# An encoder block on eight cores: the memory's keys and values between two pairs of the first feed-forward, and its first pair multiplied k by k

## The chip, the cores and the metric

The kernel runs on the 8 cores of one Trainium2 chip, with no exchange between the cores. Each core has its own queue of weights from memory (SP issues it), a TensorE for products (PE in the profile, its weight loads PEld), VectorE (DVE), ScalarE (ACT) and GpSimd (POOL). The metric is the device time of the slowest core in microseconds; smaller is better. Three runs of the kernel before took 614.46 to 616.87 us, with a median of 615.14.

## The reference, cut to what matters

One layer over 512 tokens of width 1024, with a memory of 256 rows that the tokens read once. All in float32.

```python
def rmsnorm(x, g):
    return x * rsqrt(mean(x * x, -1) + 1e-6) * g

h = x + 0.5 * swiglu(rmsnorm(x, g_ffn1), w1_gate, w1_up, w1_down)   # D_FF = 2816
n = rmsnorm(h, g_mix)
q, k, v, f, gate_f, gate_a = split(n @ w_in)
y_f = fourier_mixer(f) @ w_fourier_branch
y_a = gqa_axial_attention(q, k, v, q_gain, k_gain) @ w_attn_branch
h = h + (sigmoid(gate_f) * y_f + sigmoid(gate_a) * y_a) @ w_out

mem_n = rmsnorm(mem, g_mem)                     # the memory: 256 x 1024, no dependence on x
cq, ck, cv = rmsnorm(h, g_cross) @ w_cq, mem_n @ w_ck, mem_n @ w_cv   # 256 columns each
h = h + softmax_attention(cq, ck, cv) @ w_co    # 4 heads of 64

h = h + 0.5 * swiglu(rmsnorm(h, g_ffn2), w2_gate, w2_up, w2_down)
out = rmsnorm(h, g_final)
```

The keys `mem_n @ w_ck` and values `mem_n @ w_cv` depend on the memory alone, so they can be computed at any time before the cross attention.

## The kernel before, in words

Every core computes the first feed-forward, the norm behind it and the keys, values and Fourier inputs for all 512 tokens; queries, gates, outputs, cross attention and the second feed-forward only for its own 64 tokens.

The weights come as one stream of 105 chunks of at most 1 MB (128 x 2048 float32). SP issues them in order into buffers in SBUF: a ring of six, to which `places` adds others when their space comes free. An issue waits until the chunk that last had its buffer is used (`chunk_used`), or, for a buffer's first use, for the semaphore in `SLOT_FREE`, and everything behind it in the stream waits too.

Most chunks up to the Fourier inputs, and those of `ck` and `cv`, are **split**: ACT copies the chunk to a rounded high part (`w_hi`, made by `hi_through`), DVE subtracts it and leaves the low part in the chunk's place (`w_lo`, by `lo_through`), and `product` makes three matmuls of each product: high by high, high by low, low by high. So a split chunk needs ACT, then DVE, before PE may use it; the semaphores are `hi_made` and `lo_made`. The other chunks (the *units*) are used as they are, with the core's 64 tokens as the stationary operand.

The first feed-forward runs over eleven pairs j of chunks (gate and up, 256 columns each), six in its first half and five in its second, with the down products of a half behind its pairs. In a pair PE accumulates gate in `ps_a` and up in `ps_b` (48 matmuls of 512 columns each); DVE scales each by the tokens' row factor into `gate_t` and `up_t`, ACT makes silu, DVE the product, then ACT and DVE split it into `ff_hi` and `ff_lo`. Each engine's order is the order of its own program text: on DVE the split of the next pair's chunks stands between these steps (`lo_through(c + 2)`, `lo_through(c + 3)`).

For the first pair, chunk 0 and x are loaded in alternating quarters, and `project_new` multiplies chunk 0 k by k as they land; chunk 1 is loaded whole behind them and multiplied by `project`, with the row sum of the first norm (`sum_rows`) in its middle. POOL squares and adds half of x for this norm, ACT and DVE the other half.

The memory is loaded twice, on ACT's queue: `mem_early` behind the first feed-forward, which POOL squares and adds for its norm, and `mem` later, which POOL multiplies by the gain and the norm's factor and splits into `mem_hi` and `mem_lo`. The keys (`ck0`, `ck1`, 0.5 MB each) and values (`cv`, 1 MB) stand late in the stream. On PE their four parts (`memory_keys`, `memory_values`; 24 matmuls of 256 columns each) are put between the output projection and the cross attention, where PE would wait for other engines. POOL also does the rotary products of the head norms behind the first feed-forward (`head_norm` on DVE, `head_stat` on PE), and DVE's split of `f0` follows the second of these norms.

The parts of the late stage are combined by `combine`, which turns the two halves of a unit onto the 64 tokens once ACT has copied them out (`unit_out`).

## Time and profile before

| | |
|---|---|
| median of 3 runs (lowest to highest) | 615.14 us (614.46 to 616.87) |
| the profiled execution's own time | 616.61 us |
| its span on the slowest core (core 2) | 614.8 us |
| spans of the eight cores | 607.0 to 614.8 us |
| busy in the span: PE, DVE, ACT, POOL | 584.5, 255.8, 181.1, 60.4 us |
| moved by the queues | 106.63 MB, mean 173 GB/s |
| chain that ended last: PE, DMA, DVE | 86%, 6%, 4% |

The profile is one execution, on the core that took longest. PE is busy for 95% of the span, but that is a mean over stages: in the first 370 us the queue is busy a few tenths of the time, in the last 150 us it is nearly always busy. So the stages are looked at one by one.

### The profile page before, as it was taken

How to read it: one execution, taken by the hardware profiler on the slowest of the kernel's cores; microseconds unless marked ns; L12 is line 12 of the kernel's file. 1: busy time of each engine (PE TensorE's matmuls, PEld its weight loads, DVE VectorE, ACT ScalarE, POOL GpSimd, SP SyncE). 2: the span in 40 equal slices, each digit the busy share in tenths (PEclk: the TensorE clock that was granted, in tenths of full speed). 3: DMA queues.
4: the chain of work that ended last, by engine and by line, in shares of the span. 5: the costliest groups of instructions: out<-in, count | busy, mean ns of one | idle time of the engine just before them, and what ended most of it. 6: DMA issues, size and time to landing. Idle time of an engine off the chain costs nothing.

```text
span 614.8 us, 7172 instructions; the slowest of 8 cores (607.0 to 614.8 us)
## 1 busy us (share of the span) xinstructions
PE 584.5 (95%) x3082; PEld 452.9 (74%) x3082; DVE 255.8 (42%) x283; ACT 181.1 (29%) x224; POOL 60.4 (10%) x47
## 2 busy tenths in 40 slices
PE   3899999999999999999999999996999998899996
PEld 2688888888888888888888888575895467766632
DVE  4863535254333224425336534588643223212201
ACT  3642313223112112313115323535534332300010
POOL 4100000000000000000000001098003800000000
PEclk9999999999999999999999999997999998899999
DMA  8951323122333321312113336983819999999993
GB/s 205 322 190 69 136 70 102 52 65 90 102 138 111 113 118 69 138 43 85 44 58 113 138 136 196 323 306 101 286 57 261 291 277 345 340 337 313 330 337 129
DMA packets 17888, 106.63 MB, mean 173 GB/s; under 512 B 2368, under 2 KB 2880, under 8 KB 7360
## 3 DMA queue, kind: packets, MB, share of 16 engines
q1 hardware_dynamic: 16992, 103.39, 51.9%
q10 hardware_dynamic: 864, 2.78, 1.5%
q8 instruction: 24, 0.39, 0.3%
q14 instruction: 8, 0.07, 0.0%
HBM read 105.90 MB, written 0.26 MB: 173 GB/s over the span
## 4 chain that ended last, share of the span: by engine, by line
PE 86%; DMA 6%; DVE 4%; ACT 1%; SPq 1%; issue 1%; DVEq 0%; ACTq 0%
PE ps_b L1337 13%; PE ps_a L354 9%; PE ps_a L356 9%; PE ps_a L355 9%; PE ps_b L354 7%; PE ps_b L356 7%; PE ps_b L355 6%; DMA raw<-stream 6%; PE ps_d L356 4%; PE ps_d L354 4%; PE ps_d L355 4%; PE ps_d L1357 3%; PE ps_c L356 3%; PE ps_c L354 3%; PE ps_c L355 3%; DVE w_lo L860 1%
## 5 line engine op out<-in xcount | busy, mean ns | idle before, releaser
L860 DVE TENSOR_TENSOR w_lo<-raw,w_hi 128x2048 fp32r<-128x2048 f32 (+4 forms) x48 | 92.2, 1930 | 12.7 <-ACT w_hi L529 12.7
L529 ACT ACTIVATE w_hi<-raw 128x2048 fp32r<-128x2048 f32 (+4 forms) x48 | 75.7, 1585 | 52.6 <-PE ps_d L356 24.5
L354 PE MATMUL ps_a<-x_hi,w_hi 128*128 128x512 f32 x192 | 76.3, 397 | 11.3 <-DVE x_lo L877 11.3
L355 PE MATMUL ps_a<-x_lo,w_hi 128*128 128x512 f32 x192 | 75.7, 394 | 0.0
L356 PE MATMUL ps_a<-x_hi,w_lo 128*128 128x512 f32 x192 | 75.5, 393 | 0.0
L354 PE MATMUL ps_b<-x_hi,w_hi 128*128 128x512 f32 x176 | 69.0, 392 | 0.5 <-DVE w_lo L860 0.5
L355 PE MATMUL ps_b<-x_lo,w_hi 128*128 128x512 f32 x176 | 68.5, 389 | 0.0
L356 PE MATMUL ps_b<-x_hi,w_lo 128*128 128x512 f32 x176 | 68.5, 389 | 0.0
L1337 PE MATMUL ps_b<-raw,scaled 128*64 128x256 f32 (+1 forms) x400 | 51.9, 409 | 0.0
L354 PEld LDWEIGHTS ps_a<-x_hi,w_hi 128*128 128x128 f32 x192 | 36.6, 191 | 19.5 <-issue 11.9
L860 DVE TENSOR_TENSOR up_t<-ps_b,row_factor 128x1024 f32<-128x1024 f32 x11 | 13.5, 1225 | 76.5 <-PE ps_b L356 76.5
L355 PEld LDWEIGHTS ps_a<-x_lo,w_hi 128*128 128x128 f32 x192 | 36.6, 191 | 7.9 <-issue 0.2
L356 PEld LDWEIGHTS ps_a<-x_hi,w_lo 128*128 128x128 f32 x192 | 36.6, 191 | 7.7
L1337 PEld LDWEIGHTS ps_b<-raw,scaled 128*64 128x64 f32 x400 | 30.6, 140 | 14.4 <-issue 4.0
L529 ACT ACTIVATE ff_hi<-up_t 128x1024 fp32r<-128x1024 f32 x11 | 11.7, 1063 | 94.0 <-DVE up_t L860 94.0
L354 PEld LDWEIGHTS ps_b<-x_hi,w_hi 128*128 128x128 f32 x176 | 33.0, 188 | 7.9 <-DVE w_lo L860 0.9
L355 PEld LDWEIGHTS ps_b<-x_lo,w_hi 128*128 128x128 f32 x176 | 33.0, 188 | 7.1 <-issue 0.2
L356 PEld LDWEIGHTS ps_b<-x_hi,w_lo 128*128 128x128 f32 x176 | 33.0, 188 | 6.9
L443 POOL COPY h_own<-h 128x512 f32<-128x512 f32 x1 | 1.1, 1064 | 357.0 <-DVE h L971 357.0
L571 ACT ACTIVATE silu_t<-gate_t 128x1024 f32<-128x1024 f32 x11 | 11.7, 1061 | 81.8 <-DVE gate_t L860 81.8
L860 DVE TENSOR_TENSOR gate_t<-ps_a,row_factor 128x1024 f32<-128x1024 f32 x11 | 13.5, 1225 | 52.0 <-PE ps_a L356 51.9
L1357 PEld LDWEIGHTS ps_d<-pair_ident,unit_sb 128*128 128x128 f32 x220 | 27.0, 193 | 10.9 <-issue 8.7
(212 smaller groups left out, 960.7 us busy)
## 6 DMA issues: line engine op xcount, KB each, us to landing
raw<-stream SPq DMA_DIRECT2D x80, 1024.0 KB, 16.9
raw<-stream SPq DMA_DIRECT2D x8, 768.0 KB, 4.9
raw<-stream SPq DMA_DIRECT2D x8, 640.0 KB, 4.2
raw<-stream SPq DMA_DIRECT2D x8, 512.0 KB, 24.5
h<-xT SPq DMA_DIRECT2D x4, 512.0 KB, 10.8
raw<-stream SPq DMA_DIRECT2D x4, 256.0 KB, 9.2
mem_early<-memT ACTq DMA_DIRECT2D x1, 1024.0 KB, 19.9
mem<-memT ACTq DMA_DIRECT2D x1, 1024.0 KB, 10.6
```

Source lines behind the costliest of these rows:

```text
L354: nc.tensor.matmul(out, a[0], b[0], start=start, stop=False)
L355: nc.tensor.matmul(out, a[0], b[1], start=False, stop=False)
L356: return nc.tensor.matmul(out, a[1], b[0], start=False, stop=stop)
L443: nc.gpsimd.tensor_copy(h_own[:, :, :], h[:, :, 0:OWN]).then_inc(S["h_own_kept"], 1)
L529: return nc.scalar.activation(out, in_, ACT.Copy, scale=scale)
L571: nc.scalar.activation(silu_t[:, :, :], gate_t[:, :, :], ACT.Silu).then_inc(S["silu"], 1)
L860: return nc.vector.tensor_tensor(out, a, b, op)
L1337: last = nc.tensor.matmul(unit_bank(u)[(LOW, HIGH)[k % 2], col0:col0 + width], stack[:, k, :], raw[SLOT[c]][:, s], start=k < 2, stop=k >= ...
L1357: last = nc.tensor.matmul(turned_bank(u)[:, i * OWN:(i + 1) * OWN], unit_sb[u % 2][:, i * P:(i + 1) * P], pair_ident[:, :], start=True, st ...
```

## The change

It does two things.

**The first pair as one.** The chunks of gate 0 and up 0 are both loaded in quarters, in turn with x: a quarter of chunk 0, of x, of chunk 1. `first_pair_by_k` runs over k outermost and multiplies both chunks for each k, gate into `ps_a` and up into `ps_b`; the row sum stands behind it. Pair 1 goes to `ps_c` and `ps_d`. POOL no longer squares x; ACT and DVE do all eight tiles, and the row sum uses another bank.

**The memory inside the first feed-forward.** `ck`, `cv` and the memory itself are three split chunks of the stream behind pair 2 (`MEM_AFTER`). POOL squares and adds the memory when it lands. ACT scales the memory by its gain as it makes the high part (eight copies), DVE does the same for the low part (eight operations). `memory()` on PE makes all keys and values in one go into `ps_c` and, for the statistics, `ps_d`; the norm's factor is applied afterwards, to the keys as they are copied out, and to the values by a column that two transposes make. The second load of the memory and all of its work on POOL go. In the late stage the fillers on PE go, one piece of the output projection moves ahead of a `combine`, and the buffers that `places` adds are ordered anew.

The core of the diff:

```diff
+MEM_AFTER = 2
...
+        if _j == MEM_AFTER:
+            _chunks("ck", (D_TILES, COLS))
+            _chunks("cv", (D_TILES, COLS))
+            _chunks("mem", (D_TILES, COLS))
...
-_chunks("ck0", (D_TILES, P))
...
-_chunks("ck1", (D_TILES, P))
...
-_chunks("cv", (D_TILES, COLS))
...
-SLOT, BEFORE = places(RING, {FIRST["gf0"]: 3, FIRST["yf0"]: 1, FIRST["ck0"]: 2, FIRST["out"] + 3: 2,
-                             FIRST["cq"]: 1, FIRST["ffn2_0"] + 13: 4})
+SLOT, BEFORE = places(RING, {FIRST["gf0"]: 3, FIRST["yf0"]: 1, FIRST["out"]: 5, FIRST["co0"]: 1,
+                             FIRST["co1"]: 2, FIRST["ffn2_0"] + 1: 1})
...
+            return ps_c if j == 1 else ps_a
+
+        def up_bank(j):
+            return ps_d if j == 1 else ps_b
...
                 s = slice(QUARTER * p, QUARTER * (p + 1))
                 sp.dma_start(raw[0][:, s], stream[0, :, s]).then_inc(first_loaded[p], 16)
                 sp.dma_start(h[:, 2 * p:2 * p + 2, :], xT[:, 2 * p:2 * p + 2, :]).then_inc(x_loaded[p], 16)
-            load(1)
+                sp.dma_start(raw[1][:, s], stream[1, :, s]).then_inc(second_loaded[p], 16)
             load(2)
+            load(3)
...
+            c = FIRST["mem"]
+            mem = raw[SLOT[c]][:, :].rearrange("p (k t) -> p k t", t=MEM_LEN)
+            pool.wait_ge(raw_loaded[SLOT[c]], 16 * (USE[c] - (SLOT[c] < 2)))
+            tt(mem_sq[:, :, :], mem, mem, ALU.mult).then_inc(S["mem_squared"], 1)
+            for n, half in enumerate((4, 2, 1)):
+                pool.wait_ge(S["mem_squared"], n + 1)
+                tt(mem_sq[:, 0:half, :], mem_sq[:, 0:half, :], mem_sq[:, half:2 * half, :], ALU.add)\
+                    .then_inc(S["mem_squared" if half > 1 else "mem_sum"], 1)
...
-            pool.wait_ge(S["mem_early_loaded"], 16)
-            tt(mem_sq[:, :, :], mem_early[:, :, :], mem_early[:, :, :], ALU.mult).then_inc(S["mem_squared"], 1)
...
-            pool.wait_ge(S["mem_loaded"], 16)
-            tt(mem[:, :, :], mem[:, :, :], gain[:, G_MEM, :].unsqueeze(2).to_broadcast([P, D_TILES, MEM_LEN]),
-               ALU.mult).then_inc(S["mem_gained"], 1)
...
-                tt(mem_lo[:, s, :], mem[:, s, :], bits(mem_hi[:, s, :]), ALU.subtract).then_inc(S["mem_lo"], 1)
...
+                if d % 2 == 0:
+                    act.wait_ge(second_loaded[q], 16)
+                    copy(w_hi[1][:, s], raw[1][:, s]).then_inc(second_hi if q < 3 else S["hi_made"], 1)
...
-            hi_through(2)
+                if d == 3:
+                    hi_through(2)
             act.preload_act_table(ACT.Abs_reciprocal_sqrt)
             root(0)
             act.preload_act_table(ACT.Silu)
+            hi_through(3)
...
+                    if j == MEM_AFTER:
+                        hi_through(FIRST["mem"])
...
+                    if j == MEM_AFTER:
+                        act.preload_act_table(ACT.Abs_reciprocal_sqrt)
+                        act.wait_ge(S["mem_neg_half"], 1)
+                        nc.scalar.activation(mem_rsq[:, :], mem_neg_half[:, :], ACT.Abs_reciprocal_sqrt, scale=-2.0)\
+                            .then_inc(S["mem_root"], 1)
+                        act.preload_act_table(ACT.Silu)
+                        hi_through(FIRST["mem"] + 2)
...
-            act.dma_start(mem_early[:, :, :], memT).then_inc(S["mem_early_loaded"], 16)
...
-            act.dma_start(mem[:, :, :], memT).then_inc(S["mem_loaded"], 16)
...
+                    if n == FIRST["mem"]:
+                        dve.wait_ge(S["mem_squared"], 1)
+                        for k in range(D_TILES):
+                            s = slice(k * COLS, (k + 1) * COLS)
+                            last = nc.vector.scalar_tensor_tensor(
+                                w_lo[SLOT[n]][:, s], raw[SLOT[n]][:, s], gain[:, G_MEM, k:k + 1],
+                                bits(w_hi[HI_SLOT[n]][:, s]), ALU.mult, ALU.subtract)
+                        last.then_inc(S["lo_made"], 1)
...
+                    dve.wait_ge(*((second_hi, q + 1) if q < 3 else (S["hi_made"], 2)))
+                    minus(w_lo[1][:, s], raw[1][:, s], w_hi[1][:, s]).then_inc(second_lo if q < 3 else S["lo_made"], 1)
...
+            for d in range(D_TILES):
                 add_squares(d, 0)
-            dve.wait_ge(S["pool_summed"], len(POOL_TILES))
...
-            tt(square_sum[:, :], square_sum[:, :], pool_sum[:, :], ALU.add).then_inc(S["n_summed"], 1)
-            lo_through(2)
+                if d == 3:
+                    lo_through(2)
...
+            lo_through(3)
...
+                    if j == MEM_AFTER:
+                        lo_through(FIRST["mem"])
...
+                        refine(mem_rsq[:, :], mem_rsq[:, :], mem_neg_half[:, :], mem_newton[:, :], S["mem_root"],
...
+                        lo_through(FIRST["mem"] + 1)
+                        dve.wait_ge(S["chunk_used"], FIRST["ck"] + 1)
+                        tt(memory_k[:, :, :], ps_c[:, 0, :].rearrange("p (m t) -> p m t", t=MEM_LEN),
+                           wide(mem_rsq[:, :]), ALU.mult).then_inc(S["memory_k"], 1)
+                        lo_through(FIRST["mem"] + 2)
...
+            def first_pair_by_k():
...
                 for k in range(D_TILES):
...
+                    for m in range(2):
+                        last = product(ps_a[:, m, :], weight(0, k, m), x_part(k), k == 0, k == D_TILES - 1)
...
+                    pe.wait_ge(*((second_lo, k // 2 + 1) if k < 6 else lo_ready(1)))
+                    for m in range(2):
+                        last = product(ps_b[:, m, :], weight(1, k, m), x_part(k), k == 0, k == D_TILES - 1)
...
+            def memory():
+
+                pe.wait_ge(S["mem_sum"], 1)
+                pe.wait_ge(S["up_out"], 2)
+                nc.tensor.matmul(mem_stat_bank, ones[:, :], mem_sq[:, 0, :], start=True, stop=True)\
+                    .then_inc(S["mem_stat"], 1)
+                ck, cv, c = FIRST["ck"], FIRST["cv"], FIRST["mem"]
+                pe.wait_ge(*lo_ready(c))
+                for m in range(2):
+                    for k in range(D_TILES):
+                        last = product(ps_c[:, 0, m * MEM_LEN:(m + 1) * MEM_LEN], weight(ck, k, m), columns(c, k),
+                                       k == 0, k == D_TILES - 1)
+                last.then_inc(S["chunk_used"], 1)
+                for m in range(2):
+                    for k in range(D_TILES):
...
+                last.then_inc(S["chunk_used"], 2)
+                pe.wait_ge(S["mem_factor"], 1)
+                pe.wait_ge(S["consts_loaded"], 48)
+                for m in range(2):
+                    last = nc.tensor.transpose(mem_turn_bank[:, m * P:(m + 1) * P], mem_rsq[:, m * P:(m + 1) * P],
+                                               ident[:, :])
+                last.then_inc(S["mem_turned"], 1)
...
                     if j == 0:
-                        project_new(ps_a, c, 0)
-                        project(ps_b, c + 1, lambda: sum_rows(0))
+                        first_pair_by_k()
+                        sum_rows(0)
+                    elif j == 1:
+                        project(ps_c, c)
+                        pe.wait_ge(S["n_neg_half"], 1)
+                        project(ps_d, c + 1)
                     else:
-                        pe.wait_ge(S["gate_out"], j)
+                        pe.wait_ge(S["gate_out"], j - (j == 2))
                         project(ps_a, c)
-                        pe.wait_ge(S["up_out"], j)
+                        pe.wait_ge(S["up_out"], j - (j == 2))
                         project(ps_b, c + 1)
+                    if j == MEM_AFTER:
+                        memory()
...
-            def memory_keys(m, k_range):
...
-            memory_keys(0, range(D_TILES))
+            piece(U["out0"], 0, [("merged", 1, 0)])
             combine(U["ya1"])
-            for i in range(2):
-                piece(U["out0"], i, [("merged", 1, 0), ("merged", 2, 4)])
-                piece(U["out1"], i)
+            piece(U["out1"], 0)
+            piece(U["out0"], 1, [("merged", 2, 4)])
+            piece(U["out1"], 1)
             combine(U["out0"])
             combine(U["out1"])
-            pe.wait_ge(S["memory_k"], 1)
-            memory_keys(1, range(0, 8))
             own_stat("cross", 0)
             piece(U["cq"], 0, [("own_gained", 1, 0)])
             own_stat("cross", 1)
             piece(U["cq"], 1, [("own_gained", 2, 4)])
-            memory_values(0, range(4))
             combine(U["cq"])
-            memory_values(0, range(4, D_TILES))
-            pe.wait_ge(S["memory_k"], 2)
             pe.wait_ge(*taken_at(U["cq"]))
             for t in range(2):
                 last = nc.tensor.matmul(c_score_bank[:, t, :], memory_q[:, t, :, :], memory_k[:, t, :],
                                         start=True, stop=True)
...
-            memory_values(1, range(D_TILES))
```

What this does to the order on the engines. On DVE, around pair 2 of the first feed-forward, before (`w_lo_161` and `w_lo_162` are the chunks of pair 3):

```order
L860 TENSOR_TENSOR gate_t<-ps_a,row_factor 128x1024 [waits chunk_used]
L860 TENSOR_TENSOR w_lo_161<-raw_142,w_hi_140 128x2048 [waits hi_made]
L860 TENSOR_TENSOR up_t<-ps_b,row_factor 128x1024 [waits ff_lo,chunk_used]
L860 TENSOR_TENSOR up_t<-up_t,silu_t 128x1024 [waits up_out,silu]
L860 TENSOR_TENSOR w_lo_162<-raw_143,w_hi_141 128x2048 [waits hi_made]
L860 TENSOR_TENSOR ff_lo<-up_t,ff_hi 128x1024 [waits ff_hi]
```

The same place after; `w_lo_158`, `w_lo_159` and `w_lo_160` are `ck`, `cv` and the memory:

```order
L824 TENSOR_TENSOR gate_t<-ps_a,row_factor 128x1024 [waits chunk_used]
L824 TENSOR_TENSOR w_lo_158<-raw_139,w_hi_137 128x2048 [waits hi_made]
L824 TENSOR_TENSOR up_t<-ps_b,row_factor 128x1024 [waits ff_lo,chunk_used]
L824 TENSOR_TENSOR up_t<-up_t,gate_t 128x1024 [waits up_out,silu]
L824 TENSOR_TENSOR w_lo_159<-raw_140,w_hi_138 128x2048 [waits hi_made]
L840 SCALAR_TENSOR_TENSOR w_lo_160<-raw_141,gain,w_hi_135 128x256 [waits mem_squared,hi_made]
L840 SCALAR_TENSOR_TENSOR w_lo_160<-raw_141,gain,w_hi_135 128x256 x7
L824 TENSOR_TENSOR ff_lo<-up_t,ff_hi 128x1024 [waits ff_hi]
```

The splits beside pair 2's steps are now those of `ck` and `cv`, and eight operations on the memory stand ahead of `ff_lo`.

On PE, at the end of pair 2's up projection, before; the last rows begin pair 3's gate projection:

```order
L355 MATMUL ps_b<-x_lo,w_hi_139 128x512
L356 MATMUL ps_b<-x_hi,w_lo_166 128x512
L354 MATMUL ps_a<-x_hi,w_hi_140 128x512 [waits lo_made,gate_out]
L355 MATMUL ps_a<-x_lo,w_hi_140 128x512
L356 MATMUL ps_a<-x_hi,w_lo_161 128x512
```

After; `L1294` is the sum of the memory's squares, the rows from `L350` on the first of the keys:

```order
L351 MATMUL ps_b<-x_lo,w_hi_136 128x512
L352 MATMUL ps_b<-x_hi,w_lo_163 128x512
L1294 MATMUL ps_d<-mem_sq,ones 128x256 [waits up_out,mem_sum]
L350 MATMUL ps_c<-w_hi_135,w_hi_137 128x256 [waits lo_made]
L351 MATMUL ps_c<-w_lo_160,w_hi_137 128x256
L352 MATMUL ps_c<-w_hi_135,w_lo_158 128x256
```

The keys stand between pair 2 and pair 3, and wait for `lo_made` of the memory.

On PE, in the cross attention, before: the second piece of the query's projection (`scaled`), values (`mem_hi` as the moving operand's partner), the query's turn (`pair_ident`), more values, the scores (`memory_k`), values:

```order
L1337 MATMUL ps_b<-raw_156,scaled 64x256 [waits own_gained,raw_loaded14]
L1337 MATMUL ps_b<-raw_156,scaled 64x256 x3
L354 MATMUL ps_a<-w_hi_138,mem_hi 128x256 [waits lo_made]
...
L356 MATMUL ps_a<-w_hi_138,mem_lo 128x256
L1357 MATMUL ps_d<-pair_ident,unit_sb_75 128x64 [waits taken,unit_out]
L1357 MATMUL ps_d<-pair_ident,unit_sb_75 128x64
L354 MATMUL ps_a<-w_hi_138,mem_hi 128x256 [waits lo_made]
...
L356 MATMUL ps_a<-w_hi_138,mem_lo 128x256
L1581 MATMUL ps_c<-memory_k,memory_q 128x256 [waits taken,memory_k]
L1581 MATMUL ps_c<-memory_k,memory_q 128x256
L354 MATMUL ps_a<-w_hi_138,mem_hi 128x256 [waits lo_made]
```

After; the last rows turn the probabilities:

```order
L1373 MATMUL ps_b<-raw_153,scaled 64x256 [waits own_gained,raw_loaded14]
L1373 MATMUL ps_b<-raw_153,scaled 64x256 x3
L1393 MATMUL ps_d<-pair_ident,unit_sb_76 128x64 [waits taken,unit_out]
L1393 MATMUL ps_d<-pair_ident,unit_sb_76 128x64
L1584 MATMUL ps_c<-memory_k,memory_q 128x256 [waits taken]
L1584 MATMUL ps_c<-memory_k,memory_q 128x256
L1590 MATMUL ps_a<-ident,c_probs 128x128 [waits c_scaled]
L1590 MATMUL ps_a<-ident,c_probs 128x128
```

The turn now follows its projection, and the scores follow the turn.

## Rows read from the trace of the kernel before

**Rows 1.** Page: the span, and the 40 slices' DMA share in tenths and GB/s:
```profile
span 614.8 us, 7172 instructions; the slowest of 8 cores (607.0 to 614.8 us)
...
DMA  8951323122333321312113336983819999999993
...
GB/s 205 322 190 69 136 70 102 52 65 90 102 138 111 113 118 69 138 43 85 44 58 113 138 136 196 323 306 101 286 57 261 291 277 345 340 337 313 330 337 129
```

**Rows 2.** Stretches: length, busy PE, PEld, DVE, ACT, POOL, clock, DMA share, GB/s:
```profile
420.00:460.00 40.00, 39.06 (x287) 35.57 (x288) 25.07 (x40) 19.19 (x41) 7.94 (x7) 0.95 0.39 132
...
460.00:606.00 146.00, 138.90 (x964) 87.78 (x963) 32.29 (x71) 33.58 (x65) 18.50 (x15) 0.98 0.97 310
```

**Rows 3.** Timeline of the start (start, us, engine line op): PE, ACT, DVE:
```profile
9.84 0.77 PE L354 MATMUL ps_a<-x_hi,w_hi 128*128 128x512 f32 x1 [9.84 <-DVE x_lo L877]
...
19.25 0.47 PE L354 MATMUL ps_a<-x_hi,w_hi 128*128 128x512 f32 x1 [1.42 <-DVE x_lo L877]
...
25.43 0.50 PE L354 MATMUL ps_b<-x_hi,w_hi 128*128 128x512 f32 x1 [0.46 <-DVE w_lo L860]
...
21.14 1.92 ACT L529 ACTIVATE w_hi<-raw 128x2048 fp32r<-128x2048 f32 x1 [1.99 <-DMA raw<-stream]
...
37.55 1.23 DVE L860 TENSOR_TENSOR up_t<-ps_b,row_factor 128x1024 f32<-128x1024 f32 x1 [0.62 <-PE ps_b L356]
```

**Rows 4.** Timeline, DVE: pair 2 of the first feed-forward; a 128x256 subtraction:
```profile
81.07 1.23 DVE L860 TENSOR_TENSOR up_t<-ps_b,row_factor 128x1024 f32<-128x1024 f32 x1 [7.46 <-PE ps_b L356]
...
85.75 1.22 DVE L860 TENSOR_TENSOR ff_lo<-up_t,ff_hi 128x1024 fp32r<-128x1024 f32 x1
...
425.24 0.88 DVE L1009 SCALAR_TENSOR_TENSOR v_lo<-ps_a,token_factor,v_hi 128x256 fp32r<-128x256 f32 x2
```

**Rows 5.** Timeline, PE: around one half of the keys; after the wait for f0:
```profile
491.56 0.39 PE L354 MATMUL ps_a<-mem_hi,w_hi 128*128 128x256 f32 x1
...
494.52 1.00 PE L1357 MATMUL ps_d<-pair_ident,unit_sb 128*128 128x64 f32 x8
...
420.92 0.55 PE L354 MATMUL ps_a<-w_hi,x_hi 128*128 128x256 f32 x1 [6.18 <-DVE w_lo L860]
...
424.25 0.28 PE L354 MATMUL ps_a<-w_hi,x_hi 128*128 128x256 f32 x1
```

**Rows 6.** Timeline, DVE: head norms, and the split of f0:
```profile
397.81 1.22 DVE L860 TENSOR_TENSOR head_c<-head_c,head_a 128x1024 f32<-128x1024 f32 x1
...
401.57 2.00 DVE L991 SCALAR_TENSOR_TENSOR head_b<-head_c,head_b 128x1024 f32<-128x1024 f32 x1
...
403.61 3.29 DVE L995 SCALAR_TENSOR_TENSOR head_a<-kq,head_gain,head_b 128x1024 f32<-128x1024 f32 x1
...
411.80 2.73 DVE L991 SCALAR_TENSOR_TENSOR head_b<-head_c,head_b 128x512 f32<-128x512 f32 x1
...
418.27 2.51 DVE L860 TENSOR_TENSOR w_lo<-raw,w_hi 128x2048 fp32r<-128x2048 f32 x1
```

**Rows 7.** Timeline, POOL: squares of the memory, and a rope product:
```profile
398.14 4.36 POOL L421 TENSOR_TENSOR mem_sq<-mem_early 128x2048 f32<-128x2048 f32 x1 [18.77 <-DMA mem_early<-memT]
...
402.57 6.30 POOL L421 TENSOR_TENSOR mem_sq<-mem_sq 128x1024 f32<-128x1024 f32 x3
...
411.17 2.81 POOL L421 TENSOR_TENSOR head_c<-head_c,rope_sin 128x1024 f32<-128x1024 f32 x1
```

**Rows 8.** Timeline of the cross attention (ACT, DVE, PE) and of the last product:
```profile
511.07 0.47 ACT L529 ACTIVATE unit_sb<-ps_b,own_factor 128x256 f32<-128x256 f32 x1 [0.93 <-DVE own_factor L1172]
...
516.06 0.71 PE L1357 MATMUL ps_d<-pair_ident,unit_sb 128*128 128x64 f32 x4
...
516.81 0.61 DVE L1191 TENSOR_SCALAR memory_q<-ps_d 64x128 f32<-64x128 f32 x2 [3.53 <-PE ps_d L1357]
...
518.10 1.03 PE L1581 MATMUL ps_c<-memory_k,memory_q 128*128 128x256 f32 x4
...
594.22 1.94 PE L1337 MATMUL ps_b<-raw,ff_own 128*64 128x512 f32 x8 [1.45 <-DMA raw<-stream]
```

More of the change, by code:

```diff
@@ L1412, in _ @@
             half_by_token("v", 1, S["v_full"])
-            pe.wait_ge(S["mem_sum"], 1)
-            nc.tensor.matmul(mem_stat_bank, ones[:, :], mem_sq[:, 0, :], start=True, stop=True).then_inc(S["mem_stat"], 1)
             def position_transform():
@@ L1709 @@
     nc = _bacc.Bacc("TRN2", target_bir_lowering=False, num_devices=CORES)
[L1710 removed]
+    order = ["xT", "stream", "gains", "head_gains", "rope", "channel_dft", "position_dft", "identity",
              "pair_identity"]
```

279 lines of the change are left out of this document (113 added, 166 removed).

## Prediction, made before the change was run

> **What bounds the kernel now.** I read the page first, then the stretches, then single engines in time order. The slices show a DMA share of a few tenths up to about 370 us and nearly full from about 461 us on [rows 1]: two kernels in one. In the first feed-forward TensorE is the wall; it has a whole pair of projections of work ahead and its chunks lie ready. From 460 to 606 us the queue moves 310 GB/s at a share of 0.97, while PE is busy 138.90 of 146 us [rows 2]: both are near their limit, and the last product still waits 1.45 us for its weights [rows 8]. So an instruction added to PE ahead of 460 us costs its whole time, and work taken out behind 460 us gives the smaller of what it takes off the queue and off PE. Between them, at 414 to 421 us, PE waits 6.18 us for DVE's split of f0 [rows 5]; that stretch is worth what DVE ends earlier. The sums are made on the profiled run, 616.6 us with a span of 614.8 [rows 1], and the change is then set on the median, 615.1, which is 1.5 lower.
>
> **1. The start: -2.5 us (0 to -3.2).** Before, chunk 0 is multiplied k by k as it lands, then chunk 1 whole. PE begins at 9.84, waits 1.42 us for x_lo at 19.25 and 0.46 for chunk 1 at 25.43 [rows 3]. Chunk 1 had arrived by 21.14, when ACT could split it. The pair is done when DVE takes up_t at 37.55. After, the same 4 MB are loaded in turn (a quarter of chunk 0, of x, of chunk 1), so every k that arrives brings four products' weights instead of two, and PE has twice the work per arrival. The two waits (1.88) go, POOL's squares no longer run beside DVE, and the row sum moves behind the pair. Against that, x's later quarters stand one to three 256-KB loads later; PE needs each only after the k before it of both chunks. I take 1.88 and about a third of the 1.8 us between 19.25 and 21.14 in which PE worked for want of anything better in short steps: 2.5. The ends: nothing, if the later x makes the waits again, and 3.2, if PE never waits from 9.84 on. ACT and DVE now do all eight squares and sums; nothing waits for the sum before the pair's matmuls are through. Pair 1 goes to ps_c and ps_d, so no matmul waits for the row factor.
>
> **2. The memory inside the feed-forward: +21.4 us (20 to 23).** Three terms. (a) Arithmetic: 96 matmuls of 128x256. One half of the keys, 24 of them, took 494.52 - 491.56 = 2.96 us before [rows 5], so 4 x 2.96 = 11.8 with the sum and two transposes left out, 12.0 with them. (b) A new wait. The order shows that on PE the keys stand right behind the up projection of pair 2 and wait for the memory's low part, and that on DVE this low part stands behind up_t, the product and the split of cv, and up_t itself waits for that up projection's end. So PE runs empty while DVE does them. In the same place before, from up_t at 81.07 to ff_lo at 85.75 it is 4.68 us for exactly up_t, product and one split [rows 4]; PE did not wait then, as its next chunk had been split earlier. To this come eight 128x256 subtractions; two such took 0.88 [rows 4], so 3.5. The wait is 8.2, less 0.3 as the sum of squares runs in it: 7.9. Nothing is behind on PE that could be done first: its queue is in order, and down products, the next gate and up all stand after the keys. (c) After a stop of 6.18 us PE ran at the lower of its two levels: 15 matmuls took 424.25 - 420.92 = 3.33 us, against 1.8 at the pitch of the keys [rows 5]. The same after this stop: 1.5. Sum 12.0 + 7.9 + 1.5 = 21.4. ACT's eight scaled copies, the newton steps and the write-out of keys and values lie beside PE's next pair, whose 96 matmuls are twice as wide as the 12.0 us of (a); the ring takes three chunks more, but even at 205 GB/s [rows 1] a chunk lands in 5.1 us, half of what PE works on one. Queued behind DVE's new waits are ff_lo of pair 2 and the splits of the next two chunks, due a chunk later. The ends are 20 (a clock that holds) and 23 (the rival on POOL's squares, below).
>
> **3. The middle: -4.4 us (-2.0 to -7.5).** Before, POOL squares and adds the memory from 398.14 to 408.9 [rows 7], and in that time DVE's head norm crawls: a 128x1024 multiplication took 1.22 just before, a 128x1024 one 3.29 inside, a 128x512 one 2.73 beside the rope product [rows 6]. POOL's first rope product could start only when the adds were done. After, these squares are gone from here. At 1.22 each, the operations of 2.00 and 3.29 [rows 6] give back 2.85, so the first head norm ends at 404.05; POOL, which had its adds until 408.87, begins the rope there, 4.8 earlier. The second norm waits for DVE first and then runs beside the rope, as before. The split of f0, which ends at 420.78 (418.27 + 2.51 [rows 6]), so moves by between 2.85 and 4.8; I take 4.4, near the end that POOL sets, since POOL's and DVE's operations there took turns. PE's wait of 6.18 shrinks to 1.8. The bound -7.5 is the whole wait and the 1.5 of low clock behind it, less a hand-over; the bound -2.0 is less than the first norm's 2.85, if the second collides worse.
>
> The Trainium skill, "SBUF — State Buffer", section "Who interferes with whom", says that a VectorE instruction with two SBUF inputs contends with a GpSimd one that reads SBUF, and that whoever issues first holds the shared pair for the whole instruction. By this rule the row agrees: the 2.73 us operation ends at 414.53, 0.55 after POOL's 2.81 us product that began at 411.17 [rows 6, 7]. The same rule speaks against the change at the memory's new place, the rival on POOL's squares below.
>
> **4. The late stage: -10.1 us (-9.1 to -12.1).** Out of this stretch go ck0, ck1 and cv (2 MiB) and the second load of the memory (1 MiB): 3.146 MB. At 310 GB/s [rows 2] that is 10.1 us; at 345 and 261, the quickest and the slowest of the full slices [rows 1], 9.1 and 12.1. PE gives as much: the first half of the keys 2.96, the second half about 3.0, the turn of cq at 516.06 instead of 511.54, when ACT had it ready, 4.5, and the scores 0.7 sooner after memory_q's 0.61 at 516.81 [rows 5, 8]: 11.2. The remaining values' matmuls ran while ACT and DVE did the softmax, so they hide there. The smaller of the two, the queue's 10.1, sets the end. The queue begins this stretch when f1 is used, which moves with PE, so terms 1 to 3 carry over whole.
>
> The Trainium skill, "HBM Reference", section "Specifications (TRN2)", gives some 358 GB/s as a core's share when both cores of a pair stream; this term would be an estimate of 8.8 us by it. The trace's stretch shows 310 [rows 2], and the sum goes by that.
>
> **Sum.** -2.5 + 21.4 - 4.4 - 10.1 = +4.4: 621.0 on the profiled run, **619.5** on the median. The change moves 11.8 us of arithmetic from a stage where it was half hidden to one where PE is the wall, and adds a stop there. About half a per cent (3.1 us: 612.1 to 618.2) is what a measurement of this kernel can tell from no change.
>
> **The rivals.** *The late gains are at their large ends.* Term 3 at -7.5 (DVE free, f0 never late) and term 4 at -12.1, if the bytes leave the slow slices of 461 to 507 us: 615.1 - 2.5 + 21.4 - 7.5 - 12.1 = 614.4. For it speaks that the removed chunks were near that stretch; against, that PE's own chain gives 11.2 only. No change.
>
> *POOL's squares hold DVE.* They start when the memory lands, close to the time when DVE should split the gate chunk of pair 2. If POOL's 4.36 us [rows 7] go first, that split ends up to 4.4 later; about 3 of it I take as covered by the chunk that PE still has in hand, an estimate, and PE waits 1.5: 621.0. The rows cannot tell which comes first.
>
> *The gains stay out.* The start gives nothing, the middle 2.0, the late stage 9.1, and POOL holds DVE: 615.1 + 22.9 - 2.0 - 9.1 = 626.9. This is what happens if the later x brings PE's waits back and the second head norm meets the rope anyway.
>
> *Faster: the stream's rate rises.* The slices of 461 to 507 us moved 261 to 291 GB/s, 12.7 MB in 46.1 us, the later ones up to 345 [rows 1]. If the 9.6 MB that remain there ran at 345, they would take 27.8 us, and term 4 would be -18.3: 611.3. It decides from the point at which PE too could follow: its idle time in the stretch is 7.1 us [rows 2] and the memory's matmuls in it 11.8, 18.9 together, so no wait may remain. Against it: the share stands at 9 tenths in these slices already, so the queue had no gaps to fill.
>
> That the new wait isn't there I give no chance of its own: by the order it follows from up_t's own wait.
>
> **How the numbers follow.** Forecast 0.38, large ends 0.25, POOL's squares 0.16, gains out 0.12, the rate 0.09. The range, 613.5 to 624.5, takes in the forecast, POOL's squares and most of the large ends; it leaves out the rate and the worst of the gains that stay out, about 2 in 10. Faster by over 0.5%: the rate and little else, 0.1. Within 0.5%: the large ends and the low edge of the forecast, 0.3. Slower: the rest, 0.6.
>
> **What would show it.** Start: PE without the two waits, up_t of pair 0 taken at about 34 to 35 us. Memory: a stop of about 8 us on PE behind the up projection of pair 2, released by DVE's low part, then 96 matmuls, the first 15 or so at the low clock. Middle: DVE's head norm at 1.2 us per 128x1024 operation, PE's wait for f0 under 3 us. Late: cq's turn right behind ACT's copy, the last landing about 10 us sooner after f1 is used. I am wrong if the stop is below 5 us, if PE waits elsewhere in the feed-forward, or if the last stage shrinks by less than 9 or more than 12.

## The result, and the profile after

| | before | after |
|---|---|---|
| median (lowest to highest) | 615.37 us (614.46 to 616.87) | 627.84 us (627.59 to 630.94) |
| profiled execution, span of its slowest core | 616.61, 614.8 us | 627.65, 625.9 us |
| spans of the eight cores | 607.0 to 614.8 us | 622.8 to 625.9 us |
| read from memory | 105.90 MB | 104.85 MB |

The changed kernel is slower: the ratio is 1.0208 [1.0183, 1.0232]. The forecast was 619.5, and the range, 613.5 to 624.5, misses the median by 3.3 us. Where cores of one half of the chip ran at a lower granted clock than the others throughout, the run is left out, or only its other cores are read.

To see where the 12.5 us arose I cut the span at four instructions that both kernels have: DVE takes `up_t` of pair 2, DVE takes `up_t` of pair 10, the first product of q (`x_own` on PE), the first scores of the attention (`k_both` on PE). Each figure is the mean over the eight cores of the profiled execution, from the starts of these instructions in each core's timeline:

| stretch | before | after | difference | predicted |
|---|---|---|---|---|
| start to `up_t` of pair 2 | 80.6 | 78.6 | -2.0 | -2.5 |
| to `up_t` of pair 10: holds the memory | 239.4 | 261.4 | +22.0 | +21.4 |
| to the first product of q: holds k | 66.1 | 72.9 | **+6.8** | **0** |
| to the first scores: holds head norms and f0 | 41.7 | 38.1 | -3.6 | -4.4 |
| to the end | 183.6 | 173.6 | -10.0 | -10.1 |
| sum: mean span | 611.3 | 624.5 | +13.2 | +4.4 |

Four terms are within 0.8 us. The third stretch, in which I predicted nothing, holds 6.8 of the 8.8 us of the miss. The prediction was made on the slowest core; between the slowest cores (core 2 before, core 1 after) the same cuts give -2.6, +21.8, +7.6, -4.9 and -10.9, together +11.1. The page of after, as in [rows 1]: span, granted clock, DMA share, GB/s:

```profile
span 625.9 us, 7180 instructions; the slowest of 8 cores (622.8 to 625.9 us)
...
PEclk9999979999999999999999999799999999799998
DMA  7963126322334332221212245776592999999991
GB/s 187 319 207 127 68 68 201 89 63 58 94 102 135 130 129 77 92 110 46 81 43 84 85 144 185 220 215 212 160 267 86 287 286 328 340 344 339 340 332 67
```

The memory's chunks show in the seventh slice, 201 GB/s for 102, far below the 340 that the queue moves later. Three slices have a clock of 7 tenths, from 78, 391 and 532 us on: the predicted stop, and two places to look at.

The start, as in [rows 3] (timelines: start us, us, engine, line, operation, and in brackets the idle time before it and what ended it), PE, then DVE:

```profile
7.73 0.77 PE L350 MATMUL ps_a<-x_hi,w_hi 128*128 128x512 f32 x1 [7.73 <-DVE x_lo L850]
...
33.52 1.13 PE L1252 MATMUL ps_d<-square_sum,ones 128*128 128x512 f32 x2 [1.68 <-DVE square_sum L824]
...
44.82 1.22 DVE L824 TENSOR_TENSOR up_t<-ps_b,row_factor 128x1024 f32<-128x1024 f32 x1
```

The waits at 19.25 and 25.43 are gone. Such waits took 0.97 to 2.79 us on the eight cores before, 2.06 in the mean, and none of them is left after. That PE begins 2.1 earlier here is a difference between the two cores shown: over the eight, PE begins at 9.26 in the mean before and at 9.33 after. The squares that ACT and DVE now make alone are late: PE waits 1.68 us for the row sum on this core, 0.75 and 2.29 on two others, and DVE takes `up_t` of pair 0 at 44.82, not 37.55. The second costs nothing, since pair 1 goes to other banks.

The memory, as in [rows 4, 5]: DVE around pair 2, POOL, PE.

```profile
50.77 5.50 DVE L824 TENSOR_TENSOR w_lo<-raw,w_hi 128x2048 fp32r<-128x2048 f32 x1
56.47 1.23 DVE L824 TENSOR_TENSOR up_t<-ps_d,row_factor 128x1024 f32<-128x1024 f32 x1 [0.20 <-PE ps_d L352]
...
78.50 1.23 DVE L824 TENSOR_TENSOR up_t<-ps_b,row_factor 128x1024 f32<-128x1024 f32 x1 [7.46 <-PE ps_b L352]
79.83 1.23 DVE L824 TENSOR_TENSOR up_t<-up_t,gate_t 128x1024 f32<-128x1024 f32 x1
80.97 2.29 DVE L824 TENSOR_TENSOR w_lo<-raw,w_hi 128x2048 fp32r<-128x2048 f32 x1
83.17 3.25 DVE L840 SCALAR_TENSOR_TENSOR w_lo<-raw,gain,w_hi 128x256 fp32r<-128x256 f32 x8
```
```profile
50.52 3.60 POOL L421 TENSOR_TENSOR mem_sq<-raw 128x2048 f32<-128x2048 f32 x1 [49.03 <-DMA raw<-stream]
54.20 9.31 POOL L421 TENSOR_TENSOR mem_sq<-mem_sq 128x1024 f32<-128x1024 f32 x3
```
```profile
78.30 0.59 PE L1294 MATMUL ps_d<-mem_sq,ones 128*128 128x256 f32 x2
86.48 0.58 PE L350 MATMUL ps_c<-w_hi,w_hi 128*128 128x256 f32 x1 [7.58 <-DVE w_lo L840]
...
90.48 0.36 PE L350 MATMUL ps_c<-w_hi,w_hi 128*128 128x256 f32 x1
90.68 0.28 PE L351 MATMUL ps_c<-w_lo,w_hi 128*128 128x256 f32 x1
```

The predicted stop stands where it was expected: 7.58 us, 4.67 of it for `up_t`, the product and one split, 3.25 for the eight operations. The stop is 7.58 or 7.59 us on all eight cores. Behind it 18 matmuls take 4.00 us (86.48 to 90.48) at the lower clock level, some 1.9 more than at the later pitch of 0.12. With the arithmetic of 12.0 the terms make 21.5.

The stretch that I had not looked at: the split of the first chunk of k. ACT, DVE and PE before (no wait stands on PE), then after:

```profile
368.09 1.92 ACT L529 ACTIVATE w_hi<-raw 128x2048 fp32r<-128x2048 f32 x1 [4.89 <-PE ps_d L356]
370.04 2.29 DVE L860 TENSOR_TENSOR w_lo<-raw,w_hi 128x2048 fp32r<-128x2048 f32 x1 [4.19 <-ACT w_hi L529]
```
```profile
394.16 1.91 ACT L500 ACTIVATE w_hi<-raw 128x2048 fp32r<-128x2048 f32 x1 [11.68 <-PE ps_d L352]
396.10 2.29 DVE L824 TENSOR_TENSOR w_lo<-raw,w_hi 128x2048 fp32r<-128x2048 f32 x1 [10.98 <-ACT w_hi L500]
398.49 0.77 PE L350 MATMUL ps_a<-x_hi,w_hi 128*128 128x512 f32 x1 [4.43 <-issue]
...
404.60 0.43 PE L352 MATMUL ps_a<-x_hi,w_lo 128*128 128x512 f32 x1
404.87 0.40 PE L350 MATMUL ps_a<-x_hi,w_hi 128*128 128x512 f32 x1
```

ACT waits 11.68 us until PE has finished a product in `ps_d`, the last down product; only then can it make k's high part, DVE the low part, and PE stands for 4.43 us ("issue" means that the view names no releaser; DVE's split ends at 398.39). Then 15 matmuls run at a pitch of 0.43 where the later ones take 0.23, until 404.87: 3.0 us more. Together 7.4; on this core the stretch is 7.6 longer, in the mean of the table 6.8.

The middle, as in [rows 5, 6], DVE and PE:

```profile
428.47 1.22 DVE L988 SCALAR_TENSOR_TENSOR head_b<-head_c,head_b 128x1024 f32<-128x1024 f32 x1
429.72 1.28 DVE L992 SCALAR_TENSOR_TENSOR head_a<-kq,head_gain,head_b 128x1024 f32<-128x1024 f32 x1
...
436.50 2.75 DVE L988 SCALAR_TENSOR_TENSOR head_b<-head_c,head_b 128x512 f32<-128x512 f32 x1
...
440.71 2.84 DVE L824 TENSOR_TENSOR w_lo<-raw,w_hi 128x2048 fp32r<-128x2048 f32 x1
```
```profile
443.69 0.36 PE L350 MATMUL ps_a<-w_hi,x_hi 128*128 128x256 f32 x1 [2.49 <-DVE w_lo L824]
```

The operations of 2.00 and 3.29 now take 1.22 and 1.28; the one beside the rope product, 2.73 before, still takes 2.75. PE's wait for f0 went from 6.18 to 2.49 on these cores; over the eight cores it was 3.14 to 6.19 before, 4.93 in the mean, and is 2.48 to 2.50 after. The late stage, as in [rows 2, 8]: the stretch from f1's use to the last landing, the stretch around the cross attention, and PE in it:

```profile
481.60:615.60 134.00, 127.14 (x867) 75.19 (x865) 27.67 (x68) 29.03 (x59) 1.58 (x2) 0.96 0.96 314
530.00:541.00 11.00, 7.04 (x31) 3.44 (x29) 2.16 (x5) 2.17 (x7) 0.00 (x0) 0.54 1.01 338
```
```profile
527.76 0.66 PE L1393 MATMUL ps_d<-pair_ident,unit_sb 128*128 128x64 f32 x4 [1.17 <-ACT unit_sb L500]
529.12 1.13 PE L1584 MATMUL ps_c<-memory_k,memory_q 128*128 128x256 f32 x4 [0.70 <-DVE memory_q L1179]
532.68 1.12 PE L1590 MATMUL ps_a<-ident,c_probs 128*128 128x128 f32 x4 [2.43 <-DVE c_probs L1189]
534.58 1.97 PE L1597 MATMUL ps_d<-c_pt,memory_v 128*64 128x64 f32 x16 [0.78 <-DVE c_pt L1192]
537.30 3.68 PE L1373 MATMUL ps_b<-raw,co_own 128*64 128x512 f32 x8 [0.75 <-ACT co_own L500]
```

Before, in the same place, PE waited for the split of `cv`, and then made values while the other engines worked:

```profile
513.34 0.58 PE L354 MATMUL ps_a<-w_hi,mem_hi 128*128 128x256 f32 x1 [2.69 <-DVE w_lo L860]
```

The memory's matmuls are out of this stage, and that wait with them. Where they stood PE now waits 1.17, 0.70 and 2.43 us; the other two waits, 0.78 and 0.75, were there before. The granted clock falls to 0.54 in these 11 us.

### The profile page after: what moved, and what is told of

The parts are those of the page before. It is cut to its first block, busy times and chain, and to the rows that moved or that the text cites. A ratio compares the mean times of both kernels' runs of the same rounds, so it can differ in the third digit from the quotient of the medians.

```text
span 625.9 us, 7180 instructions; the slowest of 8 cores (622.8 to 625.9 us)
## 1 busy us (share of the span) xinstructions
PE 589.0 (94%) x3084; PEld 454.8 (73%) x3084; DVE 259.2 (41%) x303; ACT 189.0 (30%) x237; POOL 32.3 (5%) x23
## 3 DMA queue, kind: packets, MB, share of 16 engines
HBM read 104.85 MB, written 0.26 MB: 168 GB/s over the span
## 4 chain that ended last, share of the span: by engine, by line
PE 82%; DMA 6%; DVE 4%; ACT 2%; issue 2%; SPq 1%; POOL 1%; DVEq 0%; ACTq 0%
PE ps_b L1373 12%; PE ps_a L350 8%; PE ps_a L351 7%; PE ps_a L352 7%; PE ps_b L351 5%; PE ps_b L350 5%; PE ps_b L352 5%; DMA raw<-stream 5%; PE ps_c L350 5%; PE ps_c L351 4%; PE ps_c L352 4%; PE ps_d L350 4%; PE ps_d L351 4%; PE ps_d L352 4%; PE ps_d L1393 3%
## 5 line engine op out<-in xcount | busy, mean ns | idle before, releaser
L824 DVE TENSOR_TENSOR w_lo<-raw,w_hi 128x2048 fp32r<-128x2048 f32 (+3 forms) x50 | 95.2, 1913 | 28.6 <-ACT w_hi L500 28.6
L500 ACT ACTIVATE w_hi<-raw 128x2048 fp32r<-128x2048 f32 (+3 forms) x50 | 76.2, 1532 | 66.3 <-PE ps_d L352 31.3
L350 PE MATMUL ps_a<-x_hi,w_hi 128*128 128x512 f32 x176 | 71.1, 404 | 12.2 <-DVE x_lo L850 7.7
L351 PE MATMUL ps_a<-x_lo,w_hi 128*128 128x512 f32 x176 | 70.2, 399 | 0.0
L352 PE MATMUL ps_a<-x_hi,w_lo 128*128 128x512 f32 x176 | 70.0, 398 | 0.0
L350 PE MATMUL ps_b<-x_hi,w_hi 128*128 128x512 f32 x160 | 62.7, 392 | 0.0
L351 PE MATMUL ps_b<-x_lo,w_hi 128*128 128x512 f32 x160 | 62.5, 391 | 0.0
L352 PE MATMUL ps_b<-x_hi,w_lo 128*128 128x512 f32 x160 | 62.5, 391 | 0.0
L350 PEld LDWEIGHTS ps_a<-x_hi,w_hi 128*128 128x128 f32 x176 | 34.0, 193 | 20.2 <-issue 13.1
L824 DVE TENSOR_TENSOR up_t<-ps_b,row_factor 128x1024 f32<-128x1024 f32 x10 | 12.2, 1224 | 68.4 <-PE ps_b L352 68.4
L545 ACT ACTIVATE gate_t<-gate_t 128x1024 f32<-128x1024 f32 x11 | 11.7, 1063 | 82.5 <-DVE gate_t L824 82.5
L350 PEld LDWEIGHTS ps_b<-x_hi,w_hi 128*128 128x128 f32 x160 | 30.3, 190 | 6.4
L350 PE MATMUL ps_c<-ff_hi,w_hi 128*128 128x512 f32 x88 | 34.2, 389 | 0.0
L351 PE MATMUL ps_c<-ff_lo,w_hi 128*128 128x512 f32 x88 | 34.2, 389 | 0.0
## 6 DMA issues: line engine op xcount, KB each, us to landing
rope_cos<-rope ACTq DMA_DIRECT2D x1, 256.0 KB, 10.1
```

What stands on the lines that cost most here:

```text
L350: nc.tensor.matmul(out, a[0], b[0], start=start, stop=False)
L351: nc.tensor.matmul(out, a[0], b[1], start=False, stop=False)
L352: return nc.tensor.matmul(out, a[1], b[0], start=False, stop=stop)
L500: return nc.scalar.activation(out, in_, ACT.Copy, scale=scale)
L545: nc.scalar.activation(gate_t[:, :, :], gate_t[:, :, :], ACT.Silu).then_inc(S["silu"], 1)
L824: return nc.vector.tensor_tensor(out, a, b, op)
```

## The experiments

**The theory (A).** The high parts have four buffers, given out in turn (`n % N_HI` in `HI_SLOT`); k always begins with buffer 0. Before, 38 split chunks stand ahead of k, and buffer 0 was last held by number 36, the first chunk of the last down pair. `ck`, `cv` and the memory make it 41, and buffer 0 is held by number 40, the very last down chunk. So k's split waits for the end of the down products. The rival (B): something else at this place, such as k's chunk landing late, or DVE's queue.

**k's buffer, in the kernel after** (in two runs):

```diff
-HI_SLOT = {c: (n % N_HI if c < FIRST["k"] else (n - NTH_SPLIT[FIRST["k"]]) % TAIL_HI) for c, n in NTH_SPLIT.items()}
+HI_SLOT = {c: (n % N_HI if c < FIRST["k"] else (n - NTH_SPLIT[FIRST["k"]] + 1) % TAIL_HI) for c, n in NTH_SPLIT.items()}
```

> The changed kernel with one edit: the two buffers for high parts that serve from k on are taken in the other order, so that k's high part goes to the buffer of a down chunk that is used some 12 us before the last one. Theory A: what the changed kernel lost between 320 and 412 us is a wait of k's split for the last down chunk, whose buffer it has since three split chunks stand ahead of it; PE's 4.43 us of idle time ahead of k and about 2 us at the low clock behind it go: 627.8 - 6.4 = 621.4 us. Rival B: k's chunk itself comes late through the ring, which has carried three chunks more; then the buffer makes no difference: 627.8 us.

> The changed kernel with the two late buffers for high parts in the other order, once more. Theory A (k's split waited for the last down chunk): 620 to 621.5 us, 6 to 7 below the changed kernel. Rival B (k's chunk comes late): 627.8 us.

The first can be read by some cores alone, at 616.0 to 618.6 us. The second gave one time, 620.75 us (the kernel before on that chip: 613.66); the mean span of its cores is 617.3, against 624.5. By the cuts, the stretch that holds k is 66.1 us again, exactly before's, and every other one is within 0.4 of after's. ACT on core 2 has no wait:

```profile
383.39 1.90 ACT L500 ACTIVATE w_hi<-raw 128x2048 fp32r<-128x2048 f32 x1
```

**The same edit in the kernel before**, where it makes k take the buffer of the last down chunk:

> The kernel before with the same edit, which there does the opposite: k's high part gets the buffer of the last down chunk. Theory A: it gains the wait ahead of k, 4.4 us of idle PE and about 2 us of low clock, with no memory work anywhere near: 615.4 + 6.4 = 621.8 us. Rival B (the wait comes of the longer stream): 615.4 us.

Measured: 618.26 to 618.43, ratio 1.0068 [1.0045, 1.0091]. ACT, then PE:

```profile
374.35 1.91 ACT L529 ACTIVATE w_hi<-raw 128x2048 fp32r<-128x2048 f32 x1 [11.69 <-PE ps_d L356]
```
```profile
378.69 0.77 PE L354 MATMUL ps_a<-x_hi,w_hi 128*128 128x512 f32 x1 [4.43 <-issue]
...
423.60 0.36 PE L354 MATMUL ps_a<-w_hi,x_hi 128*128 128x256 f32 x1 [2.06 <-DVE w_lo L860]
```

The waits of after (11.68, 4.43) appear in the kernel before with no other part of the change, and the stretch is 73.0 us, as after. So A holds and B falls. The time rises by 4.4 (from 613.94, the kernel before on that chip) and not by the 6.8 of the stretch: with PE late, the wait for f0 is 2.06 where it was 4.93 in the mean, and 3.1 are given back in the middle (38.6 for 41.7).

**The memory's split ahead of `up_t`**, to cover the stop:

```diff
+                    if j == MEM_AFTER:
+                        lo_through(FIRST["mem"])
                     dve.wait_ge(S["chunk_used"], c + 2)
...
-                    if j == MEM_AFTER:
-                        lo_through(FIRST["mem"])
```

> The changed kernel with the split of cv and the low part of the memory moved on DVE from behind up_t and the product of pair 2 to ahead of up_t, where DVE waited 7.46 us for PE. Theory: PE's stop of 7.58 us is DVE's order and nothing else, so it goes, and the 1.7 us of low clock behind it: 627.8 - 9.3 = 618.5 us, with the keys starting right behind up. Rival: the stop only moves, as ACT's high part of gate 3 waits for the end of up 2 and stands behind two table loads; then PE waits behind the memory for up to 2 us and more at a low clock: 620 to 622 us.

Measured: 621.42, ratio 1.0116 [1.0072, 1.0159]. On core 7 DVE is done ahead of `up_t`, and PE's keys follow the up projection without a gap:

```profile
76.16 3.26 DVE L840 SCALAR_TENSOR_TENSOR w_lo<-raw,gain,w_hi 128x256 fp32r<-128x256 f32 x8 [0.90 <-ACT w_hi L500]
79.68 1.23 DVE L824 TENSOR_TENSOR up_t<-ps_b,row_factor 128x1024 f32<-128x1024 f32 x1 [0.27 <-PE ps_b L352]
```
```profile
79.72 0.47 PE L350 MATMUL ps_c<-w_hi,w_hi 128*128 128x256 f32 x1
```

The memory's stretch shrinks by 9.8 us, the stop and the low clock behind it; 2.5 come back in the last stretch (176.1 for 173.6). There six of the eight cores stay longer at the lower clock level. Core 0 (span 614.4) and core 3 (618.4), from 530 to 535 us:

```profile
530.00:535.00 5.00, 4.93 (x36) 3.73 (x34) 1.70 (x4) 2.77 (x5) 0.00 (x0) 0.75 1.02 354
```
```profile
530.00:535.00 5.00, 5.00 (x21) 3.39 (x18) 0.85 (x2) 2.90 (x4) 0.00 (x0) 0.50 1.02 356
```

**Both repairs together:**

> Both edits on the changed kernel. Theory: the two losses lie at different places and add: 627.8 - 6.4 - 9.3 = 612.1 us, below the kernel before (615.4) by 0.5%. Rival: past the feed-forward the queue of weights sets the pace, so that an earlier start is partly waited away: 615 us or more.

Measured: 613.71 to 614.45 us, ratio 1.0002 [0.9987, 1.0017]. With both stops gone the change is worth nothing; it is no gain yet.

**Both, and 24 dummy matmuls in the waits of the cross attention:**

```diff
+            def fill(n):
+                for _ in range(n):
+                    nc.tensor.matmul(ps_a[:, 1, 0:P], ones[:, :], ident[:, :], start=True, stop=True)
...
+            fill(5)
             combine(U["cq"])
+            fill(3)
...
+            fill(10)
...
+            fill(3)
...
+            fill(3)
```

The last three stand behind the scores, the turns of the probabilities and the values.

> The kernel with both edits (613.9 us in its undisturbed runs), and 24 matmuls of constants by constants, 128x128, into a bank that nobody reads, put where PE waits in the cross attention: 5 ahead of cq's turn, 3 ahead of the scores, 10 ahead of the probabilities' turn, 3 ahead of the values' product, 3 ahead of co. Theory: without the memory's matmuls in these waits PE runs at the lower level of its clock from the scores to some way into the second feed-forward (granted 0.50 from 515 to 525 us on its core 0, to 530 us on its core 7); with work in the waits it stays at the upper level, and the 4 to 8 us that this costs come back: 607 to 609 us. Rival: the waits themselves set the length of this stage and the clock only shows them; then the extra matmuls cost up to 2 us: 614 to 616 us.

Measured: 606.94 to 610.45, ratio 0.9916 [0.9882, 0.9950]. Its interval lies below that of the two repairs without the dummies and below the kernel before. Core 0 from 515 to 525 us, without the fillers, then with them:

```profile
515.00:525.00 10.00, 6.83 (x29) 3.49 (x29) 1.47 (x4) 2.16 (x8) 0.00 (x0) 0.50 0.99 338
```
```profile
515.00:525.00 10.00, 9.42 (x77) 7.27 (x75) 3.25 (x8) 4.29 (x10) 0.00 (x0) 1.00 1.00 343
```

**The dummy matmuls alone in the kernel after:**

> The changed kernel with the 24 matmuls of constants in the waits of the cross attention and no other edit. Theory: the low clock from about 530 to 541 us goes, and with it 3 to 4 us of the late stage: 624 us. Rival (these stages are set by the waits themselves): 628 to 629 us.

Measured: 624.46 to 627.38, ratio 1.0183 [1.0153, 1.0213], which overlaps the 1.0208 [1.0183, 1.0232] of after, so the times alone do not tell the two apart. By the cuts the last stretch is 171.7 us for 173.6 and every other one within 0.3 of after's: 1.9 won, for 3 to 4 expected. Four cores still show 0.89 from 530 to 545 us.

**Is the end set by the queue or by PE?** My late term came from the queue's bytes. Two kernels load six chunks of the second feed-forward by half, 3.146 MB less, as much as the change takes out of this stage, and so leave half of these weights out:

```diff
+                if c in (FIRST["ffn2_1"], FIRST["ffn2_1"] + 1, FIRST["ffn2_2"], FIRST["ffn2_3"],
+                         FIRST["ffn2_3"] + 1, FIRST["ffn2_4"]):
+                    cols //= 2
```

> The changed kernel with six chunks of the second feed-forward loaded by half, 3.146 MB less in the stage that the queue was taken to bound; the other halves hold old data, so the second feed-forward is computed from wrong weights in part, with every instruction on the engines as it was. Theory Q (the queue sets the end, the prediction's step 4): 9 to 10 us less, 618 us. Theory P (PE's chain sets it, as the last landing is 10 to 15 us ahead of the end and PE waits only 1.0 to 1.8 us behind 540 us): 0 to 1 us less, 627 us.

> The kernel before with the same six chunks loaded by half. Theory Q: 9 to 10 us less, 605 us. Theory P: only the waits of the last products for weights go, 1 to 3 us on the slowest cores: 612 to 614 us, and the 10 us that the change won behind f1 came from PE, not from the queue.

In the kernel after only some cores can be read, at 623.6 to 627.3 us, 625.0 in the mean; the cores of after's four runs took 622.8 to 629.1, 625.2 in the mean. In the kernel before the time is 613.62, ratio 0.9997 [0.9983, 1.0011]. The page's last slices of GB/s and the last product on PE:

```profile
GB/s 193 324 203 72 135 70 103 52 59 97 103 134 111 110 126 70 137 44 68 61 44 100 155 149 171 315 309 134 244 100 211 355 314 301 339 344 343 351 195 17
```
```profile
595.64 4.94 PE L1340 MATMUL ps_b<-raw,ff_own 128*64 128x512 f32 x22
```

The last two slices move 195 and 17 GB/s for 337 and 129 in [rows 1], and the last product no longer waits as in [rows 8], yet the time is the same to a fifth of a per cent. So PE's own chain sets the end, and 3.146 MB are worth 1.0 us at most, by the lower end of the interval. The trace of the kernel before had shown it: behind 450 us PE waited for weights 0.9 to 3.6 us in all on five cores and not at all on the other three.

**The first pair chunk by chunk**, with the new order of loads kept (two loops over k instead of one):

> The changed kernel with the loads in the new order (a quarter of chunk 0, of x, of chunk 1 in turn), but PE multiplies chunk 0 for all k first and chunk 1 behind it. Theory: the gain of the start is that every arrival feeds two chunks; with one, PE waits for x's later quarters and has chunk 1's 48 matmuls left when the last x_lo is made (23.5 us in the changed kernel), so the pair ends about 3 us later: 627.8 + 3 = 631 us, and up_t of pair 2 at 81 to 82 in place of 78.5. Rival: the gain comes of the earlier first matmul (7.73 in place of 9.84) and of POOL no longer beside DVE, whatever PE's order: 627.8 us.

> The kernel of e9 once more, as the clock was low in most of that run. Theory: with PE taking chunk 0 whole and chunk 1 behind it, the waits for x_lo come back (1 to 3 us) and all of chunk 1 is left when the last x_lo is made, so up_t of pair 2 is taken 2 to 3 us later than in the changed kernel (77.4 to 79.7 on its eight cores): about 631 us in all. Rival: 627.8 us, and up_t as in the changed kernel.

The first gave no time. The second: 630.2 us, ratio 1.0255 [1.0223, 1.0286], 2.4 above after; `up_t` of pair 2 is taken at 80.9 for 78.6, and the other stretches are within 0.6 of after's. PE's waits for x_lo come back, 2.4 us a core in the mean; on core 6:

```profile
16.60 0.47 PE L350 MATMUL ps_a<-x_hi,w_hi 128*128 128x512 f32 x1 [2.02 <-DVE x_lo L850]
...
22.80 0.47 PE L350 MATMUL ps_a<-x_hi,w_hi 128*128 128x512 f32 x1 [1.76 <-DVE x_lo L850]
```

All of the start's gain is the order on PE; the rest of this part of the change (the new order of loads, the squares off POOL, the other banks) gains nothing without it: `up_t` of pair 2 stood at 80.6 before the change.

**POOL's squares cut to one tile of eight, in the kernel before:**

```diff
+            tt(mem_sq[:, 0:1, :], mem_early[:, 0:1, :], mem_early[:, 0:1, :], ALU.mult).then_inc(S["mem_sum"], 1)
```

It replaces the product of all tiles and the three additions.

> The kernel before with POOL's squares of the memory cut to one operation of 128x256 in place of one of 128x2048 and three adds; the memory's norm is then wrong, since seven of its eight tiles are left out, and the rest is as it was. Theory (step 3): these squares hold DVE in the first head norm and POOL's rope behind them; without them the norm's operations take 1.2 us, PE's wait for f0 falls from 6.2 to about 2 us on the cores that have it and the low clock behind it shortens: 615.4 - 4 to 5 = 611 us on the slowest cores. Rival: the wait for f0 is set by DVE's other work: 615 us.

Measured: ratio 0.9963 [0.9919, 1.0007], inconclusive, on a chip on which both kernels took some 626 us. The trace shows the mechanism, on cores 0 and 1, whose stretch that holds k is 66.1 us as before: the wait for f0 is 2.06 and the stretch with the head norms 38.6 for 41.7. On core 0 DVE's head norm takes what it takes after, and the split of f0 begins 12.6 us behind its first operation, for 16.7 in [rows 6] and 12.2 after.

```profile
401.37 1.22 DVE L987 SCALAR_TENSOR_TENSOR head_b<-head_c,head_b 128x1024 f32<-128x1024 f32 x1
402.63 1.28 DVE L991 SCALAR_TENSOR_TENSOR head_a<-kq,head_gain,head_b 128x1024 f32<-128x1024 f32 x1
...
413.94 2.52 DVE L856 TENSOR_TENSOR w_lo<-raw,w_hi 128x2048 fp32r<-128x2048 f32 x1
```
```profile
416.60 0.36 PE L354 MATMUL ps_a<-w_hi,x_hi 128*128 128x256 f32 x1 [2.06 <-DVE w_lo L856]
```

## Why the prediction was wrong

**The step that failed** is in term 2, that of three more chunks only the ring takes notice ("the ring takes three chunks more"). The sum so puts the stretch that holds k at nothing, and lets "terms 1 to 3 carry over whole" behind it. I counted what the three chunks do to the ring of landed chunks and not to the second ring, that of the four high buffers, whose turn they shift by three. The shift puts k behind the last down product: +6.8 us by the cuts, made again in the kernel before by one edit and taken out of the kernel after by the same edit. PE waiting elsewhere was one of the signs that I had named for being wrong. With +6.8 the sum would have been +11.2: 627.8 on the profiled run, against 627.65, and 626.3 on the median, against 627.84. The 1.5 between them is what the sum took off to come from the profiled run to the median: before, the profiled run was among the longer ones, and after, it is not. The rival of the gains that stay out gave 626.9, near in number only: start and middle did gain.

**The start** (-2.5, measured -2.0): the waits went as predicted, and their 2.06 in the mean is the size of the gain. Two details were wrong: something does wait for the sum, PE for 1.68 us on the core shown, and `up_t` of pair 0 comes at 44.82, not at 34 to 35. That x's later quarters would not hurt holds for the order k by k alone.

**The memory** (+21.4, measured +22.0): the stop 7.58 for 7.9, the low clock 1.9 for 1.5, the rest as reckoned.

**The rival on POOL's squares** came about in its mechanism, at almost no price. POOL began at 50.52, DVE's split at 50.77, and it took 5.50 for the 2.29 of its like, 3.2 late. It ended at 56.27, and DVE then still waited 0.20 for PE's last product of pair 1: PE had work for all of it. "SBUF — State Buffer", section "Who interferes with whom", in the Trainium skill says that of the two the one that issues first holds the shared port; the rows agree in the order: DVE's split ended 2.15 us behind POOL's product (54.12), about what one takes elsewhere.

**The middle** (-4.4, measured -3.6): the head norm is at 1.2 us an operation, and f0's wait 2.49 for a predicted 1.8. The forecast took its 6.18 from the slowest core, where the mean was 4.93; between the slowest cores the stretch is 4.9 shorter. The second norm still meets the rope product, which the bound of 2.0 had allowed for. The squares on POOL are the cause by two runs: without them alone the kernel before has f0's wait at 2.06, and the kernel after without k's stop keeps its 38.1.

**The late stage** (-10.1, measured -10.0) is a right size for a wrong reason. I took the smaller of queue and PE and let the queue decide; halving loads shows that the queue does not. PE's 11.2 was the term; between the slowest cores the stretch is 10.9 shorter. A part of it that was lost has a place: without the memory's matmuls PE waits at three more steps of the cross attention and its clock falls, and dummy matmuls there win 1.9 us back (the stretch is then 171.7, 11.9 below before's). In the Trainium skill, "TensorE: Matmul & The Clock Gate", section "HAM oscillation — how this bites in real kernels", short bursts between waits make the clock fall again and again, for waits on loads; here the waits are on ACT and DVE, and the row shows one such fall: 0.54 from 530 to 541 us.

**The rate of the stream** as a rival is out by the same experiment: where the queue does not set the end, a faster queue can win no more than PE's waits for weights, 2.0 us on the slowest core.

What stays open: what POOL's squares alone are worth in the whole time (the interval takes in 1), and why the lower clock lasts longer on six cores than on two in the kernel with the covered stop.
